# Attention in pairs of heads with 64-row score products, fused bias and maximum, and division after the value product

**Profiler page.** The page is one execution under the profiler, slowest core; times in us unless marked ns, Lnnn a source line. Parts: engine busy times, 40 slices in busy tenths (PEclk is TensorE's granted clock), DMA queues, the critical chain, the costliest instruction groups (busy, mean ns, idle before and its releaser), DMA issues.

```text
span 1227.7 us, 14957 instructions
## 1 busy us (share of the span) xinstructions
PE 1192.9 (97%) x5652; PEld 990.8 (81%) x5652; DVE 443.9 (36%) x739; ACT 450.7 (37%) x708; POOL 524.5 (43%) x286
## 2 busy tenths in 40 slices
PE   7999999999999999999999989899999999999997
PEld 6888778988888888888887777678988888888886
DVE  4040272632222221001516898965322222220005
ACT  4372243233233232122427777752423323222111
POOL 4538316154444444446244333363344444444441
PEclk9999999999999999999999999989999999999999
DMA  8303203152222222224021212142222222222221
GB/s 328 137 35 137 104 1 129 43 206 99 77 98 103 103 103 87 85 103 171 18 103 72 84 46 84 44 138 69 97 78 100 103 103 103 85 86 103 104 69 68
DMA packets 22110, 119.76 MB, mean 98 GB/s; under 512 B 2464, under 2 KB 6944, under 8 KB 9136
## 3 DMA queue, kind: packets, MB, share of 16 engines
q1 hardware_dynamic: 16976, 109.68, 24.9%
q10 hardware_dynamic: 5088, 9.45, 2.2%
HBM read 117.02 MB, written 5.24 MB: 100 GB/s over the span
## 4 chain that ended last, share of the span: by engine, by line
PE 84%; DVE 11%; ACT 2%; DMA 2%; issue 1%; POOL 0%; SPq 0%; DVEq 0%; POOLq 0%; ACTq 0%
PE bank L1198 26%; PE bank L1200 26%; PE bank L1199 26%; DVE s_r_p L1130 2%; DVE s_neg_max L1120 2%; DMA s_raw<-stream 2%; DVE bank L1116 2%; DVE s_pt_lo L1135 1%; PE bank L1260 1%; PE bank L1394 1%; PE bank L1403 1%; DVE s_r_k_lo L1098 1%; DVE s_r_q L1104 1%; DVE s_r_o L1145 1%; ACT s_r_k_hi L644 1%
## 5 line engine op out<-in xcount | busy, mean ns | idle before, releaser
L765 POOL TENSOR_TENSOR s_w_lo<-s_raw,s_w_hi 128x1024 fp32r<-128x1024 f32 x183 | 440.1, 2410 | 531.4 <-ACT s_w_hi L442 531.4
L442 ACT ACTIVATE s_w_hi<-s_raw 128x1024 fp32r<-128x1024 f32 x183 | 192.2, 1057 | 399.2 <-PE bank L1200 371.2
L1198 PE MATMUL bank<-s_t_hi,s_w_hi 128*128 128x512 f32 x832 | 324.8, 390 | 0.0
L1200 PE MATMUL bank<-s_t_hi,s_w_lo 128*128 128x512 f32 x832 | 324.0, 389 | 0.0
L1199 PE MATMUL bank<-s_t_lo,s_w_hi 128*128 128x512 f32 x832 | 324.0, 389 | 0.0
L1200 PEld LDWEIGHTS bank<-s_t_hi,s_w_lo 128*128 128x128 f32 x832 | 156.2, 188 | 32.9
L1198 PEld LDWEIGHTS bank<-s_t_hi,s_w_hi 128*128 128x128 f32 x832 | 156.2, 188 | 31.0
L1199 PEld LDWEIGHTS bank<-s_t_lo,s_w_hi 128*128 128x128 f32 x832 | 156.3, 188 | 30.9
L1198 PE MATMUL bank<-s_w_hi,s_a_hi 128*128 128x512 f32 x352 | 137.1, 390 | 0.0
L1200 PE MATMUL bank<-s_w_hi,s_a_lo 128*128 128x512 f32 x352 | 137.0, 389 | 0.0
L1199 PE MATMUL bank<-s_w_lo,s_a_hi 128*128 128x512 f32 x352 | 136.9, 389 | 0.0
(11 more groups left out here) (148 smaller groups left out, 1298.8 us busy)
## 6 DMA issues: line engine op xcount, KB each, us to landing
s_raw<-stream SPq DMA_DIRECT2D x97, 1024.0 KB, 4.8
s_ln_gb<-ln_gb ACTq DMA_DIRECT2D x4, 1024.0 KB, 6.0
bias_rows<-rel_bias ACTq DMA_DIRECT2D x1, 3072.0 KB, 13.2
s_h<-x SPq DMA_DIRECT2D x1, 2048.0 KB, 16.8
s_r_b<-bias_rows ACTq DMA_DIRECT2D x16, 128.0 KB, 3.5
s_x_t<-x_t SPq DMA_DIRECT2D x3, 512.0 KB, 9.7
out<-s_h SPq DMA_DIRECT2D x3, 512.0 KB, 2.6
s_raw<-stream SPq DMA_DIRECT2D x2, 256.0 KB, 4.2
```

Of the source, the lines that this page charges most:

```text
L442: nc.scalar.activation(w_parts(n, slice(0, SLAB))[0], raw[:, pair % RAWS, n % 2, :], ACT.Copy).then_inc(hi_done, 2 if n == 1 else 1)
L765: nc.gpsimd.tensor_tensor(lo, raw[:, place // 2 % RAWS, n % 2, :], hi.bitcast(F32), ALU.subtract).then_inc(lo_done, 2 if n == 1 else 1)
L1198: nc.tensor.matmul(out, l_hi, r_hi, start=start, stop=False, skip_group_check=skip)
L1200: return nc.tensor.matmul(out, l_lo, r_hi, start=False, stop=stop, skip_group_check=skip)
```

**Starting point.**

| quantity | before |
|---|---|
| time, median of 3 | 1231.19 us (1230.65 to 1232.05) |
| time of the profiled execution | 1229.4 us |
| its span | 1227.7 us |
| TensorE matmuls busy (PE) | 1192.9 us, 97% |
| TensorE weight loads busy (PEld) | 990.8 us, 81% |
| VectorE busy (DVE) | 443.9 us, 36% |
| ScalarE busy (ACT) | 450.7 us, 37% |
| GpSimd busy (POOL) | 524.5 us, 43% |
| chain that ended last | PE 84%, DVE 11%, ACT 2%, DMA 2%, issue 1% |

**Computes.**

```python
def rpa_mixer(x, w_in, rel_bias, w_out):
    q, k, v = jnp.split(x @ w_in, 3, axis=-1)
    q = q.reshape(B, nc, CHUNK, RPA_HEADS, RPA_HEAD_DIM) * (RPA_HEAD_DIM ** -0.5)
    ...
    def one_chunk(c):
        ...
        s = jnp.einsum('bihd,bjhd->bhij', q_c, k_c).astype(jnp.float32) + bias
        valid = (c * CHUNK - pad + band_pos) >= 0
        p = jax.nn.softmax(jnp.where(valid, s, NEG_INF), axis=-1)
        return jnp.einsum('bhij,bjhd->bihd', p.astype(v_c.dtype), v_c)
    o = lax.map(one_chunk, jnp.arange(nc))
    ...
    return o @ w_out
```

**Modification.** A pair of heads shares one split of k and of q, over all 128 rows; the copies of k into the other half of the rows are gone. A unit's score is made of three products of 64 rows, and those of the two heads take turns, each head in its own half of the rows and its own bank. The order of units in a pair goes tile by tile with the two heads next to each other. VectorE adds the bias and takes the (negated) maximum in one instruction over all keys. The weights stay unscaled: the inverses of a pair's eight row sums are computed at once, spread on ScalarE, turned by four transposes on TensorE, and multiplied into the pair's output on VectorE. The value product of a pair comes in one part for each head, in the next pair's steps 2 and 3. Early splits of four weight slabs of the next stage move to other places and times. `unit(s)` gives pair, tile and head.

```diff
...
-        r_q = get("r_q", [P, 2, 2, SEQ], F32R)
-        r_k_hi = get("r_k_hi", [P, 2, 2, SEQ], F32R)
-        r_k_lo = get("r_k_lo", [P, 2, 2, SEQ], F32R)
+        r_qk = [{name: get(f"{name}{parity}", [P, SEQ], F32R) for name in ("q_hi", "q_lo", "k_hi", "k_lo")} for parity in range(2)]
         pt_hi = get("pt_hi", [P, TILES * (TILES + 1), P], F32R)
         pt_lo = get("pt_lo", [P, TILES * (TILES + 1), P], F32R)
-        r_b = get("r_b", [P, 2, 2, 2 * P])
-        r_o = get("r_o", [P, RPA_PAIRS - 1, SEQ])
+        r_o = [get(f"r_o{p}", [P, SEQ]) for p in range(RPA_PAIRS // 2)]
+        r_b = get("r_b", [P, 2, 2, SEQ])
+        r_o += [get(f"r_o{p}", [P, SEQ]) for p in range(RPA_PAIRS // 2, RPA_PAIRS)]
         r_half = get("r_half", [P, SEQ])
+        inv_wide = get("inv_wide", [P, PAIR_UNITS, RPA_D])
...
+        def unit(s):
+            return s // PAIR_UNITS, s % PAIR_UNITS // 2, s % 2
+        TURNS = []
+        for s in range(UNITS):
+            TURNS.append(("unit", s))
+            if s % PAIR_UNITS == 1 and s > 1:
+                TURNS.append(("inverse", s // PAIR_UNITS - 1))
+        TURNS.append(("inverse", RPA_PAIRS - 1))
+        def turn_bank(kind, i):
+            return 4 + TURNS.index((kind, i)) % 2
         def weight_blocks(s):
-            hd, t = s // TILES % 2, s % TILES
+            _, t, hd = unit(s)
             if hd == 0:
...
                 if p >= 2:
-                    act.wait_ge(s_biased, 2 * TILES * (p - 1))
+                    act.wait_ge(s_biased, PAIR_UNITS * (p - 1))
                 for hd in range(2):
...
                     start = (2 * p + hd) * P * BIAS_ROW + P - 1
-                    act.dma_start(r_b[:, p % 2, hd, :], bass.AP(a["bias_rows"].tensor, start, [[BIAS_ROW - 1, P], [1, 2 * P]])
+                    act.dma_start(r_b[:, p % 2, hd, 2 * P:], bass.AP(a["bias_rows"].tensor, start, [[BIAS_ROW - 1, P], [1, 2 * P]])
                                   ).then_inc(bias_full[p % 2], 16)
-            def k_high(p, hd):
+            def k_high(p):
...
                 if p >= 2:
-                    act.wait_ge(s_done, 2 * TILES * (p - 1))
-                for out_rows in (own_half(hd), other_half(hd)):
-                    nc.scalar.activation(r_k_hi[out_rows, p % 2, hd, :], bank[0][own_half(hd), :], ACT.Copy).then_inc(k_hi_done, 1)
-            def k_low_twice(p, hd):
-                act.wait_ge(k_lo_done, 2 * p + hd + 1)
-                nc.scalar.activation(r_k_lo[other_half(hd), p % 2, hd, :], r_k_lo[own_half(hd), p % 2, hd, :].bitcast(F32),
-                                     ACT.Copy).then_inc(k_twice, 1)
-            def q_high(p, hd):
+                    act.wait_ge(s_done, PAIR_UNITS * (p - 1))
+                nc.scalar.activation(r_qk[p % 2]["k_hi"][:, :], bank[0][:, :], ACT.Copy).then_inc(k_hi_done, 1)
+            def q_high(p):
                 act.wait_ge(slab_done, RPA_KQ + 2 * p + 2)
-                rows = own_half(hd)
-                nc.scalar.activation(r_q[rows, p % 2, hd, :], bank[1][rows, :], ACT.Copy, scale=RPA_D ** -0.5).then_inc(q_hi_done, 1)
+                if p >= 2:
+                    act.wait_ge(s_done, PAIR_UNITS * (p - 1))
+                nc.scalar.activation(r_qk[p % 2]["q_hi"][:, :], bank[1][:, :], ACT.Copy, scale=-(RPA_D ** -0.5)).then_inc(q_hi_done, 1)
...
-            for hd in range(2):
-                k_high(0, hd)
+            k_high(0)
...
-            for hd in range(2):
-                k_low_twice(0, hd)
-            for hd in range(2):
-                q_high(0, hd)
+            q_high(0)
...
-                hd, t = s // TILES, s % TILES
+                p, t, hd = unit(s)
...
-                if hd >= 2 and t == 0:
-                    act.wait_ge(pv_done, hd - 1)
+                if p >= 1 and t == 0:
+                    act.wait_ge(pv_done, 2 * p - 1 + hd)
...
-                                     bank[4 + s % 2][:, 0:(t + 1) * P].rearrange("p (j c) -> p j c", c=P),
+                                     bank[turn_bank("unit", s)][:, 0:(t + 1) * P].rearrange("p (j c) -> p j c", c=P),
...
-                act.wait_ge(o_summed, 2 * p + 2)
-                nc.scalar.activation(t_hi[:, p, :], r_o[:, p, :], ACT.Copy).then_inc(o_hi, 1)
-            def last_pair_high(hd):
-                rows = own_half(hd)
-                act.wait_ge(o_summed, RPA_HEADS - 1 + hd)
-                nc.scalar.activation(t_hi[rows, RPA_PAIRS - 1, :], r_o[rows, 0, :], ACT.Copy).then_inc(last_hi, 1)
-            PAIR_HIGH = UNITS - 2 * TILES - 2
+                act.wait_ge(o_scaled, p + 1)
+                nc.scalar.activation(t_hi[:, p, :], r_o[p][:, :], ACT.Copy).then_inc(o_hi, 1)
+            def exponents(s):
+                _, t, hd = unit(s)
+                act.wait_ge(s_biased, s + 1)
+                if s >= 4:
+                    act.wait_ge(p_turned, s - 3)
+                nc.scalar.activation(r_p[:, s % 4, 0:(t + 1) * P], bank[2 + hd][:, 0:(t + 1) * P], ACT.Exp,
+                                     bias=neg_max[:, s:s + 1], scale=-1.0, accum_out=row_sum[:, s:s + 1]).then_inc(exp_done, 1)
+            def spread_inverse(p):
+                act.wait_ge(inverted, p + 1)
+                if p >= 1:
+                    act.wait_ge(inv_turned, p)
+                units = inv_sum[:, p * PAIR_UNITS:(p + 1) * PAIR_UNITS]
+                nc.scalar.activation(inv_wide[:, :, :], units.unsqueeze(2).to_broadcast([P, PAIR_UNITS, RPA_D]), ACT.Copy
+                                     ).then_inc(inv_spread, 1)
+            PAIR_HIGH = UNITS - PAIR_UNITS - 1
...
-                p, step, t = s // (2 * TILES), s % (2 * TILES), s % TILES
-                if s < UNITS:
-                    act.wait_ge(max_done, s + 1)
-                    if s >= 4:
-                        act.wait_ge(p_turned, s - 3)
-                    nc.scalar.activation(r_p[:, s % 4, 0:(t + 1) * P], bank[2 + s % 2][:, 0:(t + 1) * P], ACT.Exp,
-                                         bias=neg_max[:, s:s + 1], accum_out=row_sum[:, s:s + 1]).then_inc(exp_done, 1)
+                p, step = s // PAIR_UNITS, s % PAIR_UNITS
...
-                if ahead and step == 3:
-                    k_high(p + 1, 0)
+                if ahead and step == 2:
+                    k_high(p + 1)
...
-                    q_high(p + 1, 0)
+                    q_high(p + 1)
+                if s < UNITS and s % 2 == 0:
+                    exponents(s)
+                    exponents(s + 1)
+                if 1 <= p < RPA_PAIRS and step in (3, 4):
+                    head_half(2 * (p - 1) + step - 3)
...
-                if ahead and step == 3:
-                    k_high(p + 1, 1)
-                    split_hi(RPA_KQ + 2 * (p + 1) + RING)
-                if ahead and step in (4, 5):
-                    k_low_twice(p + 1, step - 4)
-                if ahead and step == 6:
-                    q_high(p + 1, 1)
-                    split_hi(RPA_KQ + 2 * (p + 1) + 1 + RING)
-                if s >= 2 * TILES and t == 0 and s < UNITS:
-                    head_half(s // TILES - 2)
-                if p >= 1 and step == 1 and p + 1 < RPA_PAIRS:
+                if 1 <= p < RPA_PAIRS and step == 2:
+                    spread_inverse(p - 1)
+                if ahead and step in (3, 7):
+                    split_hi(RPA_KQ + 2 * (p + 1) + step // 7 + RING)
+                if p >= 1 and step == 1 and ahead:
...
-                if s == UNITS - 2:
+                if s == UNITS - 1:
...
-                if s in (UNITS - 6, UNITS - 4, UNITS, UNITS + 1):
-                    split_hi(FFN_IN[1] + (UNITS - 6, UNITS - 4, UNITS, UNITS + 1).index(s))
+                if s == UNITS - 5:
+                    split_hi(FFN_IN[1])
+                if s == UNITS:
+                    split_hi(FFN_IN[1] + 1)
...
+            spread_inverse(RPA_PAIRS - 1)
+            split_hi(FFN_IN[1] + 2)
...
-            last_pair_high(0)
...
-            last_pair_high(1)
+            split_hi(FFN_IN[1] + 3)
+            pair_high(RPA_PAIRS - 1)
...
                 for hd in range(2):
-                    own(nc.gpsimd.tensor_scalar(r_b[:, p % 2, hd, :], r_b[:, p % 2, hd, :],
-                                                far_bias[:, 2 * p + hd:2 * p + hd + 1], None, ALU.subtract))
-                nc.gpsimd.memset(r_b[0:CHUNK, p % 2, :, P + CHUNK:2 * P], NEG_INF).then_inc(bias_ready, 1)
+                    own(nc.gpsimd.tensor_scalar(r_b[:, p % 2, hd, 2 * P:], r_b[:, p % 2, hd, 2 * P:],
+                                                far_bias[:, 2 * p + hd:2 * p + hd + 1], -1.0, ALU.subtract, ALU.mult))
+                nc.gpsimd.memset(r_b[0:CHUNK, p % 2, :, 3 * P + CHUNK:], -NEG_INF).then_inc(bias_ready, 1)
+            pool.wait_ge(slab_done, RPA_V)
+            nc.gpsimd.memset(r_b[:, :, :, 0:2 * P], 0.0).then_inc(bias_zeroed, 1)
             pool.wait_ge(far_full, 16)
...
                 pool.wait_ge(o_hi, p + 1)
```

(260 more changed lines are left out.)

**Estimate beforehand.** VectorE was taken to bound the attention stage, with TensorE setting the pace after the change: seven pairs save 15 us, the last pair about 4, its tail costs about 1, in sum -18 us, so 1213 us, range 1202 to 1227.

**Outcome.** The edit cost 0.62% of the run time.

The changed kernel takes 1239.67 us (median of 6, 1236.04 to 1243.13) against 1231.62 us before; the ratio is 1.0062, 95% interval [1.0049, 1.0075]. It is slower, by 0.6%. Its profiled execution took 1237.21 us with a span of 1235.5 us.

What follows compares the result with a forecast made beforehand.

Steps and rivals of the forecast that it cites:

- VectorE bounds the stage, and the change frees it: Attention stage: TensorE waits for VectorE, busy 17.95 of 20 us; the change cuts VectorE from 18.3 to about 10 us a pair.
- the 10 us a pair that was forecast: Attention stage: VectorE's need per pair of heads after the change, about 10 us, against 18.3 us before.
- TensorE then sets the pace at about 18.3 us a pair: Attention stage: TensorE paces each pair at about 18.3 us instead of 20.4, saving 2.1 x 7 = 15 us.
- the turning of the inverses: Attention stage, TensorE: four transposes for the inverses add at most 0.6 us a pair.
- four score terms of 0.58 us against three: Scores on TensorE: four terms a pair, 2.3 us, before; six of 64 rows after, three paid if overlapping, 1.7 us.
- The two heads' 64-row products overlap: Scores on TensorE: two heads' products overlap in the array, 1.7 us a pair, otherwise 3.5; overlap held likelier, three to one.
- The last pair saves about 4 us, the tail behind it costs 1: Last pair, without projection pieces between scores: shorter steps save about 4 us; last heads' longer tail (inverse, scaling) costs about 1.
- The strongest way to the other side: Attention stage: serial 64-row products (+1.2 us a pair) and 2 us of new waits a pair give about 1240 us; slower 0.09.
- the round trip of scores: Attention stage: the two-unit round trip through score, bias, exponent and back leaves 2 us of new waits a pair.

**Why the prediction was wrong.**

The kernel was to become 1.5% faster and became 0.6% slower, 1239.67 against 1231.62 us. The main cause is a new wait on a shared PSUM bank (the place where TensorE's results land). The late division turns (transposes) the inverses of a pair's row sums on TensorE into one of the two banks that also take the turned weights, and that bank stays taken until the pair's output is summed and scaled, in the pair of the timeline from 702.86 to 709.04 us. TensorE stood still behind it in seven pairs, 9.1 us in all by its waits. With those four transposes issued one step later, and no other work changed, the ratio to the kernel before went from 1.0062 to 0.9976 [0.9967, 0.9986], some 10.6 us less, and the period of a pair from 21.04 to 19.71 us. A second wait, 2.97 us and about 3 us with TensorE's granted clock at its lower level behind it, came from the last pair's first projection product standing before its operand was ready; with the operand made earlier alone the ratio fell to 1.0035 [1.0025, 1.0044], and with both it is 0.9932 [0.9916, 0.9949], 1223.05 us. Without these two waits the change makes the kernel faster by 0.7%, less than half of the 1.5% forecast; the changes between 64 and 128 rows on TensorE, 1.3 us a pair, are some 10 us over the eight pairs, about what is missing.

Point by point:

- *VectorE bounds the stage, and the change frees it.* Right. It was busy 17.95 of 20 us and is busy 9.59, close to the 10 us a pair that was forecast; its share of the chain fell from 11% to 2%. The one instruction for bias and maximum took 716 ns for 512 columns where the maximum alone had taken 683.
- *TensorE then sets the pace at about 18.3 us a pair, with no other wait.* This step failed twice: a pair took 21.04 us. It took the removal of one wait for the removal of waiting: the turning of the inverses was priced by its matmuls (at most 0.6 us) and it was not asked where they land and who is kept from that place until when. That is the 1.3 us a pair of the main cause. And TensorE's own work is 19.71 us a pair and not 18.3: of 18.5 us before, 0.6 go (four score terms of 0.58 us against three), about 0.4 come for the inverses (0.53 us measured, of which 0.17 are the change to 64 rows behind them), and 1.3 come for the changes between 64 and 128 rows, which the sum left out; 18.5 - 0.6 + 0.4 + 1.3 = 19.6, and 0.1 stays unaccounted. (The forecast's 18.3 comes out only with 0.4 for the inverses; with the 0.6 that it names as the most it would have been 18.5.)
- *The two heads' 64-row products overlap.* Right. Two products of 512 columns pass in 0.23 us, and with the same products over all 128 rows the kernel took 4.2 us more and a pair 0.40 us more. But of the 1.73 us a pair that the overlap saves on six products, 1.3 are given back by the changes of rows: the timeline shows 0.17 us lost going to 64 rows and 0.09 us coming back. The Trainium skill, TensorEngine Tiling (Array Packing), Key Properties, says that changing the tiling mode drains TensorE. This trace agrees with it by those two gaps.
- *The last pair saves about 4 us, the tail behind it costs 1.* Wrong. From its first scores to the last transpose behind the norm the last pair took 73.6 us before and 78.0 after. The first projection product moved from behind a unit's scores to right behind the pair's first ones, ahead of its operand. With that operand made earlier it took 74.4 us, and with the later inverses too 72.3: the saving, without the two waits, is 1.3 us. The clock had its part: the last pair stood at 0.50 for 6.8 us before and for 6.8 us after, and not at all with both edits.
- *The strongest way to the other side, about 1240 us by serial products and 2 us of new waits a pair.* The time came out so, the reason by half: there were new waits, 1.3 us a pair, and not in the round trip of scores but on the bank; and the products were not serial. That the sum met 1239.67 us is in part luck, as the row changes, 1.3 us a pair, stood where serial products would have added 1.2.

What stays open: 2.3 of the 7.8 us between the two profiled executions lie ahead of the attention, in code that is the same. At about 13 us TensorE waits there for the low part of the input (2.8 us after, none in the trace of before), and the clock behind that wait is at 0.50 for 3.4 us; all runs that start from the changed kernel show that wait too, from 0.6 to 3.1 us, the fastest of them with the longest. No run here was made to explain why it comes.

**What to carry to other kernels.**

Before work goes to an engine's instruction stream, list the buffer that its result occupies, what releases that buffer, and which later instruction of the same engine needs it; an intermediate that is read late should be made late (here 10.6 us), or have a place of its own, which was not tried. When a bottleneck engine is relieved, recompute the period from the next engine's full list, with the price of entering and leaving each mode, and look at each hand-over between stages, where there is no other work to fill a late operand. Small-row products overlap, but four short visits a pair gave back three quarters of their gain here; fewer and longer visits should keep more of it, which no run here shows.

**What the runs showed of the hardware.**

- Two 64-row fp32r matmuls in disjoint halves of the rows, into different banks, passed in the time of one: 0.23 us for 2 x 512 columns, 0.12 us for 2 x 256.
- A visit to 64 rows between 128-row work cost 0.17 us on entry and 0.09 us on leaving by the starts in the timeline, and about 0.33 us by the period of a pair with and without such visits, the scores being taken over 64 or over all 128 rows (1.3 us for four).
- After an idle stretch of 2.97 us TensorE's clock was at the lower level for about 3 us: 512 columns took 0.43 us and then 0.23 again. The idle stretches of 1.3 us in the middle of the stage left it at 1.00. In the last pair of the kernel before it fell within a wait of 2.05 us and stayed at 0.50 for 6.8 us.
